# adaLN products in native fp32, their column blocks spread over the stages of a two-layer trunk kernel

**Profile.** How to read it: one execution, slowest core, us unless ns; L and a number is a source line. 1 busy time by engine, 2 the same in 40 slices (tenths; PEclk the granted TensorE clock), 3 DMA queues, 4 the chain that set the end, 5 groups by cost and what they waited for, 6 DMA issues and landing times.

```text
span 2073.1 us, 23522 instructions
## 1 busy us (share of the span) xinstructions
PE 1841.8 (89%) x8511; PEld 1429.2 (69%) x8511; DVE 1213.6 (59%) x1509; ACT 1017.7 (49%) x1361; POOL 869.9 (42%) x350
## 2 busy tenths in 40 slices
PE   4799999999788799999985998999897799999996
PEld 1277778777553488887863877787675577787774
DVE  3434646652443577787875266366524377788775
ACT  5543444443345566666652433444423365565662
POOL 4644544444325544344431644444342144433441
PEclk8899999999878899999996999999997799999998
DMA  7843332232237678777772433322232177777773
GB/s 261 261 140 107 122 122 82 88 103 94 82 120 230 207 263 276 264 265 262 248 258 66 138 122 101 122 82 91 93 102 81 41 244 263 244 262 258 252 268 126
DMA packets 181995, 352.94 MB, mean 170 GB/s; under 512 B 8389, under 2 KB 13708, under 8 KB 181902
## 3 DMA queue, kind: packets, MB, share of 16 engines
q1 hardware_dynamic: 171936, 342.91, 49.5%
q10 hardware_dynamic: 9968, 8.83, 1.3%
HBM read 348.04 MB, written 3.67 MB: 170 GB/s over the span
## 4 chain that ended last, share of the span: by engine, by line
PE 54%; DVE 20%; DMA 12%; ACT 6%; issue 5%; POOL 2%; ACTq 1%; DVEq 0%; SPq 0%
PE ps L469 41%; DMA raw<-w_e_gate 6%; DVE wxl L1893 6%; DMA raw<-w_e_up 4%; PE ps L478 3%; PE ps L519 2%; PE ps L819 2%; ACT wh L981 2%; POOL wl L1452 2%; PE ps L837 1%; PE ps L696 1%; DVE y L1920 1%; ACT wxh L1361 1%; DVE hTl L1546 1%; DVE qk L1776 1%
## 5 line engine op out<-in xcount | busy, mean ns | idle before, releaser
L1452 POOL TENSOR_TENSOR wl<-raw,wh 128x1024 fp32r<-128x1024 f32 x216 | 536.5, 2487 | 703.7 <-ACT wh L981 703.2
L1467 POOL TENSOR_TENSOR wxl<-raw,wxh 128x1024 fp32r<-128x1024 f32 x128 | 328.0, 2582 | 461.5 <-ACT wxh L1361 461.5
L1361 ACT ACTIVATE wxh<-raw 128x1024 fp32r<-128x1024 f32 x384 | 390.3, 1054 | 232.3 <-DMA raw<-w_e_down 81.7
L981 ACT ACTIVATE wh<-raw 128x1024 fp32r<-128x1024 f32 x264 | 275.4, 1053 | 329.2 <-PE ps L469 265.2
L469 PE MATMUL ps<-wxh,xeT 128*128 128x512 f32 x1024 | 350.9, 394 | 8.7 <-DVE wxl L1893 8.7
L1893 DVE TENSOR_TENSOR wxl<-raw,wxh 128x1024 fp32r<-128x1024 f32 x256 | 340.8, 1357 | 10.6 <-ACT wxh L1361 10.3
L469 PE MATMUL ps<-wh,hTh 128*128 128x512 f32 x720 | 294.0, 408 | 3.1 <-ACT vv L1150 1.7
L469 PE MATMUL ps<-wh,hTl 128*128 128x512 f32 x720 | 283.8, 394 | 0.0
L469 PE MATMUL ps<-wl,hTh 128*128 128x512 f32 x720 | 283.6, 394 | 0.0
L469 PEld LDWEIGHTS ps<-wxh,xeT 128*128 128x128 f32 x1024 | 194.4, 190 | 53.6 <-DVE wxl L1893 6.7
L469 PE MATMUL ps<-wxh,eaT 128*128 128x512 f32 x512 | 176.0, 416 | 34.0 <-DVE eaT L1944 34.0
(11 more groups left out here) (222 smaller groups left out, 2617.8 us busy)
## 6 DMA issues: line engine op xcount, KB each, us to landing
raw<-w_e_gate SPq DMA_DIRECT2D x64, 1024.0 KB, 5.3
raw<-w_e_up SPq DMA_DIRECT2D x64, 1024.0 KB, 5.4
raw<-w_e_down SPq DMA_DIRECT2D x64, 1024.0 KB, 5.2
raw<-w_in SPq DMA_DIRECT2D x60, 1024.0 KB, 5.2
raw<-w_mod SPq DMA_DIRECT2D x48, 1024.0 KB, 5.1
raw<-w_br_b SPq DMA_DIRECT2D x8, 1024.0 KB, 5.0
raw<-w_out SPq DMA_DIRECT2D x8, 1024.0 KB, 5.0
raw<-w_br_a SPq DMA_DIRECT2D x4, 1024.0 KB, 5.2
```

What stands on the lines that cost most here:

```text
L981: act.activation(wh[:, p % RING, :, :], raw[:, c % RAW, s:s + 2, :], ACT.Copy).then_inc(sem("hi_done"), 1)
L1361: act.activation(wxh[:, q % RING_MOE, :, :], raw[:, place, s:s + 2, :], ACT.Copy).then_inc(sem("hi_done"), 1)
L1452: pool.tensor_tensor(wl[:, p % RING, :, :], raw[:, p // 2 % RAW, s:s + 2, :], wh[:, p % RING, :, :].bitcast(F32), ALU.subtract).then_inc(s ...
L1467: pool.tensor_tensor(wxl[:, q % RING_MOE, :, :], raw[:, expert_chunk(l, 0, q // 2)[0], 2 * (q % 2):2 * (q % 2) + 2, :], wxh[:, q % RING_MO ...
```

**Timings so far.**

- time, median of 3 (lowest, highest): 2072.89 us (2067.94, 2079.48)
- profiled execution: time, span: 2075.3 us, 2073.1 us
- TensorE busy, share of the span: 1841.8 us, 89%
- VectorE, ScalarE, GpSimd busy: 1213.6, 1017.7, 869.9 us
- chain that ended last, by engine: PE 54%, DVE 20%, DMA 12%, ACT 6%, issue 5%, POOL 2%
- DMA in the first two of 40 slices: 261 GB/s each

**Computes.**

```python
for l in range(DEPTH):                                  # DEPTH = 2, D_MODEL = 1024
    mod_ctx = (silu(c_ctx) @ w_mod[l] + b_mod[l])       # w_mod (2, 1024, 6144)
    mod_lat = (silu(c) @ w_mod[l] + b_mod[l])
    # 128 context rows use mod_ctx, 256 latent rows use mod_lat
    shift1, scale1, gate1, shift2, scale2, gate2 = split(mod, 6)
    h = rms_norm(x, norm1_w) * (1 + scale1) + shift1
    z = h @ w_in                                        # 1024 x 7680
    y_a, y_b, y_c = gmlp(u_a, v_a), rms_norm(diff_attention(q, k, v)), dft2(f_in)
    merged = sum_b sigmoid(g_b) * (y_b @ w_br_b)
    x = x + gate1 * (merged @ w_out)
    h2 = rms_norm(x, norm2_w) * (1 + scale2) + shift2
    x = x + gate2 * moe(h2)                             # router, 16 experts, top 2 of one group
```

**Patch.** The adaLN blocks are multiplied in native fp32 straight from the raw chunks, with the stationary operand widened to 32 columns (two used, the rest zero), and the block's rows land on partitions 0 to 31; the split of these weights is gone. A block's eight 128-row slices follow one another on the same PSUM rows. Layer 0 does only blocks 0 to 3 in front. Blocks 6 to 9 stand between dense pairs 3 to 12, blocks 4 and 5 at pairs 63 to 66 beside the output norm, blocks 10, 11 and the next layer's 0 to 3 beside the router. Column biases are added on VectorE, gate biases by a row in the spread. ScalarE's small loads of a layer are issued earlier in layer 0, and behind pair 3's split in layer 1.

```diff
+MOD_FRONT = (0, 1, 2, 3)
+MOD_DENSE = (6, 7, 8, 9)
+MOD_TURNED = (4, 5)
+MOD_LAST = (10, 11)
+GATES = MOD_TURNED + MOD_LAST
...
+MODS_AFTER = {3: [(6, 0), (6, 1)], 5: [(7, 0)], 7: [(7, 1)], 9: [(8, 0), (8, 1)], 11: [(9, 0), (9, 1)],
+              63: [(4, 0), (4, 1)], 65: [(5, 0), (5, 1)]}
...
+def beside_router(l):
+
+    return [(l, n) for n in MOD_LAST] + ([(l + 1, n) for n in MOD_FRONT] if l + 1 < DEPTH else [])
...
+        def mod_part(l, n, half, bank):
+
+            c = MOD_CHUNK[l, n, half]
+            pe.wait_ge(landed[c % RAW], landed_at(c))
+            for j in range(4):
+                last = pe.matmul(ps[0:32, bank, :], cs[:, 4 * half + j, :], raw[:, c % RAW, j, :],
+                                 start=half == 0 and j == 0, stop=half == 1 and j == 3)
+            last.then_inc(sem("mod_used"), 1)
+
+        def turn_columns(l, n, slot, bank, at0):
+
+            pe.wait_ge(sem("modrow_done"), BLOCKS.index((l, n)) + 1)
+            for k in range(4):
+                last = pe.matmul(ps[:, bank, at0 + 2 * k:at0 + 2 * k + 2], modrow[:, slot, k * P:(k + 1) * P], sel2[:, :],
+                                 start=True, stop=True)
+            last.then_inc(sem("col_acc"), 1)
+
+        def spread_gate(l, n, slot, bank, g):
+
+            if g == 0:
+                pe.wait_ge(sem("modrow_done"), BLOCKS.index((l, n)) + 1)
+                pe.wait_ge(sem(f"bmod_in{n % 2}"), 16 * (GATE_BLOCKS.index((l, n)) // 2 + 1))
+            pe.matmul(ps[:, bank, :], selb[:, g, :], modrow[:, slot, :], start=True, stop=True
+                      ).then_inc(sem("gate_acc"), 1)
+
+        def gates_before(l, n, g):
+            return 2 * GATE_BLOCKS.index((l, n)) + g
+
+        def modulation(blocks):
+
+            def spread(i, half):
+                l, n = blocks[i]
+                if n in GATES:
+                    if i or half:
+                        pe.wait_ge(sem("gate_done"), gates_before(l, n, half))
+                    spread_gate(l, n, i % 2, 2, half)
+                elif half == 0:
+                    turn_columns(l, n, i % 2, 5, 8 * n)
 
             for i, (l, n) in enumerate(blocks):
-                first, number = block_pair(l, n)
                 if i >= 2:
-                    pe.wait_ge(sem("modrow_done"), number - 1)
-                for q in range(PAIRS_BLOCK):
-                    p = first + q
-                    wait_pair(p)
-                    for j in range(2):
-                        k = 2 * q + j
-                        for w in (wh, wl):
-                            last = pe.matmul(ps[0:4, n % 2, :], cs[:, k, :], w[:, p % RING, j, :],
-                                             start=k == 0 and w is wh, stop=k == KD - 1 and w is wl)
-                    last.then_inc(sem("pair_used"), 1)
-                    if i and q >= 2:
-                        if q == 2:
-                            pe.wait_ge(sem("modrow_done"), number)
-                        if i == 1 and q == 2:
-
-                            pe.wait_ge(sem("cols_in"), cols_in)
-                            pe.wait_ge(sem("const_in"), 16 * N_CONST)
-                            if len(blocks) > MOD_BLOCKS - MOD_EARLY:
-                                transpose(ps[:, 5, 64:89], srow[:, :])
-                        spread(*blocks[i - 1], q - 2)
+                    pe.wait_ge(sem("modrow_done"), BLOCKS.index((l, n)) - 1)
+                for half in range(2):
+                    mod_part(l, n, half, i % 2)
+                    if i:
+                        spread(i - 1, half)
+                    elif half and n in MOD_FRONT:
+                        pe.wait_ge(sem("const_in"), 16 * N_CONST)
+                    if n == MOD_FRONT[0] and half:
+
+                        pe.wait_ge(sem("cols_in"), COLS_IN * (l + 1))
+                        transpose(ps[:, 5, 64:64 + 57], srow[:, :])
...
+            def beside_dense(p):
+
+                if p == 3:
+                    pe.wait_ge(sem("aux_free"), at("aux_free", l, R_DFT))
+                    mod_part(l, 6, 0, 6)
+                    mod_part(l, 6, 1, 6)
+                elif p == 5:
+                    mod_part(l, 7, 0, 7)
+                elif p == 7:
+                    mod_part(l, 7, 1, 7)
+                    turn_columns(l, 6, 0, 6, 0)
+                elif p == 9:
+                    pe.wait_ge(sem("mcol_done"), 4 * l + 1)
+                    mod_part(l, 8, 0, 6)
+                    mod_part(l, 8, 1, 6)
+                    turn_columns(l, 7, 1, 7, 0)
+                elif p == 11:
+                    pe.wait_ge(sem("mcol_done"), 4 * l + 2)
+                    mod_part(l, 9, 0, 7)
+                    mod_part(l, 9, 1, 7)
+                    turn_columns(l, 8, 0, 6, 0)
+                elif p == 12:
+                    turn_columns(l, 9, 1, 7, 0)
+                elif p == 63:
+                    pe.wait_ge(sem("exp_done"), at("exp_done", l, 3 * HEADS))
+                    mod_part(l, 4, 0, 6)
+                    mod_part(l, 4, 1, 6)
+                elif p == 65:
+                    mod_part(l, 5, 0, 7)
+                    mod_part(l, 5, 1, 7)
+                    spread_gate(l, 4, 0, 6, 0)
+                elif p == 66:
+                    pe.wait_ge(sem("gate_done"), gates_before(l, 4, 1))
+                    spread_gate(l, 4, 0, 6, 1)
+                    spread_gate(l, 5, 1, 7, 0)
+                    pe.wait_ge(sem("gate_done"), gates_before(l, 5, 0))
+                    spread_gate(l, 5, 1, 6, 1)
+                    pe.wait_ge(sem("gate_done"), gates_before(l, 5, 1) + 1)
...
+        def mod_row(l, n, slot, bank):
+
+            act.wait_ge(sem("mod_used"), MOD_COUNT[l, n, 1])
+            done = BLOCKS.index((l, n)) + 1
+            act.activation(modrow[:, slot, :], ps[0:32, bank, :], ACT.Copy).then_inc(sem("modrow_done"), 1)
+            if n in GATES:
+                act.wait_ge(sem("modrow_done"), done)
+                act.dma_start(modrow[2:3, slot, :], io["b_mod"][bass.ds(l, 1), n * W:(n + 1) * W]
+                              ).then_inc(sem(f"bmod_in{n % 2}"), 16)
+
+        def gate_row(l, n, bank, g):
+
+            act.wait_ge(sem("gate_acc"), 2 * GATE_BLOCKS.index((l, n)) + g + 1)
+            act.activation(gbc[:, n // 10, g, (n % 2) * W:(n % 2 + 1) * W], ps[:, bank, :], ACT.Copy
+                           ).then_inc(sem("gate_done"), 1)
+
+        def mod_columns(l, n, bank):
+
+            act.wait_ge(sem("col_acc"), COL_BLOCKS.index((l, n)) + 1)
+            o = 8 * (n - MOD_DENSE[0])
+            act.activation(mcol[:, o:o + 8], ps[:, bank, 0:8], ACT.Copy).then_inc(sem("mcol_done"), 1)
...
+        def small_loads(l):
+            rows = [(anorm[:, :], io["a_norm_w"][bass.ds(l, 1), :].broadcast_to([P, W])),
+                    (lamv[:, :, :], io["lambda_qk"][bass.ds(l, 1), :, :].broadcast_to([P, 4, DQ])),
+                    (ws[:, :, :], io["a_w_s"][bass.ds(l, 1), :, :, :].rearrange("a g p q -> p (a g) q")),
+                    (rope0[:, :, :, :], io["t_rope"])]
+            for dst, src in rows:
+                act.dma_start(dst, src).then_inc(sem("small_in"), 16)
+            for i, name in enumerate(("q_norm_w", "k_norm_w")):
+                for m in range(MAPS):
+                    act.dma_start(qkn[:, i, m, :], io[name][bass.ds(l, 1), :].broadcast_to([P, DQ])
+                                  ).then_inc(sem("qkn_in"), 16)
+            for dst, src in ((dft_lat, io["t_dft_lat"]), (dft_pr, io["t_dft_pr"]), (dft_ch, io["t_dft_ch"])):
+                act.dma_start(dst[tuple([slice(None)] * len(dst.shape))], src).then_inc(sem("dft_in"), 16)
+
+        small_loads(0)
...
-            act.wait_ge(sem("x_ready"), at("x_ready", l, 0))
-            rows = [(anorm[:, :], io["a_norm_w"][bass.ds(l, 1), :].broadcast_to([P, W])),
-                    (lamv[:, :, :], io["lambda_qk"][bass.ds(l, 1), :, :].broadcast_to([P, 4, DQ])),
-                    (ws[:, :, :], io["a_w_s"][bass.ds(l, 1), :, :, :].rearrange("a g p q -> p (a g) q")),
-                    (rope0[:, :, :, :], io["t_rope"])]
-            for dst, src in rows:
-                act.dma_start(dst, src).then_inc(sem("small_in"), 16)
-            for i, name in enumerate(("q_norm_w", "k_norm_w")):
-                for m in range(MAPS):
-                    act.dma_start(qkn[:, i, m, :], io[name][bass.ds(l, 1), :].broadcast_to([P, DQ])
-                                  ).then_inc(sem("qkn_in"), 16)
-            for dst, src in ((dft_lat, io["t_dft_lat"]), (dft_pr, io["t_dft_pr"]), (dft_ch, io["t_dft_ch"])):
-                act.dma_start(dst[tuple([slice(None)] * len(dst.shape))], src).then_inc(sem("dft_in"), 16)
...
+            if l:
+                hi_to(4)
+                act.wait_ge(sem("x_ready"), at("x_ready", l, 0))
+                small_loads(l)
             hi_to(6)
             evac(0)
+            hi_to(7)
+            mod_row(l, 6, 0, 6)
...
+        pool.memset(cs[:, :, :], 0.0).then_inc(sem("cs_zero"), 1)
...
```

(234 more changed lines are left out.)

133 lines of the change are left out of this document (37 added, 96 removed).

**Estimate beforehand.** The prediction took the dense stage as TensorE-bound and asked where TensorE was idle elsewhere. Terms of -54, -8, -45, -3, +63, +40 and +5 summed to about -2 us, giving 2070 us, range 2045 to 2095.

**Effect.** Slower: a run takes 0.91% more time than it did.

The changed kernel takes 2095.43 us (median of 20 runs, 2081.71 to 2107.61) against 2076.04 us of the kernel before on the same chip: ratio 1.0091, 95% interval 1.0068 to 1.0114. The prediction said 2070 us, and slower by over 0.5% with a chance of 0.30. Every ratio in this document is to the kernel before on the same chip; times taken on different chips are compared through these ratios.

A forecast was written before the change was run, and what follows sets the result against it.

The forecast's parts named there:

- the small loads: ScalarE's small loads before the fourth dense pair: 8 us off the path; layer 1 counted as -8.
- about 110 us of gains: Whole kernel: front -54, small loads in layer 1 -8, router of layer 0 -45, router of layer 1 -3.
- 108 us of costs: Whole kernel: dense stage 63, output norm +40, new waits between TensorE and ScalarE +5.
- the front: Before the dense stage: with four blocks instead of ten, the fourth dense pair starts near 68 instead of 122.3 us, -54.
- the routers: Layer 0's router falls from 151.5 to 107 us, -45; in layer 1 block 10 hides beside the norm, -3.
- the dense stage: TensorE-bound dense pairs: four native blocks per layer with their turns cost 31.5 us, twice 63.
- the output norm: Two gate blocks beside it cost 13.8 us plus gate spreads and waits, about 20 us per layer, +40.
- 48 us of loading and 20 us of norm: Front: four blocks, x and small loads need about 48 us, then 20 us of norm.
- The other side that was named: Row copies and column turns stall TensorE in the dense stage, loads crowd the front: 2095 us; slower had chance 0.30.
- The price of a native block: Each adaLN block on TensorE: eight fp32 matmuls take 6.9 us, against 3.7 us for split products before.

**Why the prediction was wrong.**

**What failed was the small loads: a path that was wrong, and a cost that stood at nothing.** The prediction put about 110 us of gains against 108 us of costs, and came to 2 us faster. Measured in the traces, the gains of the front and the routers were about 95 us, the costs of the dense stage and the output norm about 116, the other stages nearly cancel, and the kernel became 0.9% slower.

**The main cause.** The prediction took the eleven small loads that ScalarE issues between the first norm and the dense stage for 8 us on the path in each layer, because they stand on the chain of waits. It counted their move as a gain, and their earlier issue in layer 0 only as bytes to be loaded in the front, with no price for ScalarE's time. They had not been in TensorE's way: TensorE was already at work on the dense pairs 0 to 2 while they were issued, and waited only 0.6 to 0.7 us for the fourth pair. This is TensorE's timeline of the kernel before, first dense matmul and the fourth pair's first, layer 0 and then layer 1:

```profile
107.64 0.78 PE L469 MATMUL ps<-wh,hTh 128*128 128x512 f32 x1
...
122.30 0.50 PE L469 MATMUL ps<-wh,hTh 128*128 128x512 f32 x1 [0.71 <-POOL wl L1452]
...
1130.30 0.78 PE L469 MATMUL ps<-wh,hTh 128*128 128x512 f32 x1
...
1145.52 0.50 PE L469 MATMUL ps<-wh,hTh 128*128 128x512 f32 x1 [0.61 <-POOL wl L1452]
```

With the loads issued behind the fourth pair's split in the kernel before, and nothing else changed, the time was 2077.15 us, ratio 1.0032 (1.0011 to 1.0052), where the prediction's terms ask for 0.992. And where the change put those of layer 0, in the front, they did harm: ScalarE issued until 22.5 us, its norm sums and the first row copy came 6 us late, TensorE idled 6.4 us and then ran at a granted clock of 0.50 (1.2 GHz) for some 6 us. With these loads taken out of the front and the rest of the change kept, the dense stage started 9.5 us earlier and the time was 2070.23 us, ratio 0.9998 (0.9965 to 1.0030), against 1.0091 and again 1.0071 with them. The small loads in the front are what made the change slower instead of neutral. That TensorE waited for ScalarE, which was issuing them, is shown by the trace. That ScalarE's time alone is to blame is not shown: with SyncE issuing the same loads the wait moved to the weight chunks (2094.91 us, ratio 1.0083), and with ScalarE issuing them one chunk took 15.0 us to land instead of 5.3, behind a wait that hid it.

**The front was also measured between unlike points.** The prediction set the end of the norm, near 68 us, against the start of the fourth dense pair before, 122.3 us, and took 54 us. At the end of the norm TensorE starts the first pair (67.5 us), and had started it at 107.6 us before; the fourth pair starts at 82.4 us. The three pairs between are work that stays, so the gain is 40 us.

**That the norm ended near 68 us is luck.** The prediction reached it as 48 us of loading and 20 us of norm. The norm's first transposes do start at 48.5 us, but the chain of waits from 6.8 to 67.9 us holds no load: it runs through ScalarE's issuing, the first row and TensorE's products. With the small loads taken out of the front these transposes start at 39.0 us and the dense stage at 58.1; there too the chain of waits runs from the first row on through TensorE's products, and not through weight chunks.

**The other side that was named, and the same number.** The prediction said that stalls of TensorE in the dense stage, for the row copies and column turns, and loads crowding the front could bring 2095 us. The time came out there, but not that way: in the fourteen dense pairs with blocks 6 to 9 TensorE was not stalled (below), and in the front it waited for ScalarE.

**The price of a native block was right.** It said 6.9 us; the trace has 6.99. The Trainium skill ("FP8 and Floating Point Precision", TensorE Precision Notes) says that true FP32 takes four passes through the array. The trace comes near that: 512 columns at full clock take 0.87 us in native fp32 (6.99 over eight matmuls) and 0.23 us in a matmul of the split parts (8.38 over 36), 3.8 times. The fourteen dense pairs grew by 69 us over two layers (predicted 63), with TensorE busy 73.8 of 74 us there in layer 0, so the round trips with ScalarE did not stall it.

**The output norm cost 47 us for 40,** partly given back behind it (-5), and the routers gave 55 for 48.

**Costs that only were hidden.** With three quarters of the matmuls of the six blocks beside the dense stage left out, the stages gave back 34.6 us (14.2, 10.7, 4.3 and 5.4) of the 62 taken out: with the matmuls gone the chain of waits runs through the loading of weight chunks, 7.4 to 8.3 us each, and TensorE waits 5.8 us for a gate's bias row. So cheaper products there would not earn their full price.

**Native products alone, with the early loads, were no gain.** With all blocks left where they stood and only the form of the product changed, the kernel took 2081.85 us, ratio 1.0050 (1.0018 to 1.0081): what fell away from the chain of waits, TensorE's longer products took over. Before, the splits held 33% of it in the front and 26% in layer 0's router, and waits for weights 13% and 4%; with the native form the products held 49% and 56%. This run had the early small loads too, so it doesn't say what the form would do without them; that wasn't tried.

**Still open:** the step from 1.0091 and 1.0071 to 0.9998 is 15 to 19 us, more than the 9.5 us that the front shows. The experts blur it: those of layer 0 vary by up to 29 us between executions of these kernels. Without them the profiled executions took 1287 and 1294 us in the changed kernel and 1277 with the loads out of its front, 10 and 17 us apart; of that 9.5 and 8.9 lie in the front, and the two executions of the changed kernel themselves differ by 6. What more the loads do, if anything, isn't known.

**What to carry to other kernels.**

A piece of the chain of waits can be worth no more than the gap of the engine at its end: look up in that engine's own timeline what it did meanwhile (here 0.7 us of gap behind 8 us of chain) before counting it as a gain. Compare the same instruction before and after, not two that stand near each other. Loads that "can be issued earlier" hold the engine that issues them, and must not stand ahead of the first thing that another engine waits for.

**What was not expected of the hardware.**

Issuing the eleven small loads took ScalarE 9.8 us in the front (12.74 to 22.52) and SyncE 18 us (4.47 to 22.7), with single issues of 7.82 and 4.92 us among others of 0.45. In the kernel before, the same eleven took ScalarE 8.2 us, with one of 3.05, while the DMA engines were busy for 0.54 of the time; in the front of the changed kernel they were busy throughout (a share of 1.08 while ScalarE issued). So an engine can be held at an issue for several us; what holds it isn't shown. In the front of the changed kernel TensorE idled 6.4 us behind full-clock work, and the granted clock was 0.50 (1.2 GHz) from 28 to 34 us; without the idle time it was 1.00 (2.4 GHz) there.
